# A hybrid attention and mixture-of-experts layer: stick and soft attention paired in TensorE's array, modulation summed as rows

**Profile.** How to read it: one execution, slowest core, us unless ns; L and a number is a source line. 1 busy time by engine, 2 the same in 40 slices (tenths; PEclk the granted TensorE clock), 3 DMA queues, 4 the chain that set the end, 5 groups by cost and what they waited for, 6 DMA issues and landing times.

```text
span 1615.7 us, 33623 instructions
## 1 busy us (share of the span) xinstructions
PE 1494.4 (92%) x13714; PEld 780.9 (48%) x13714; DVE 392.2 (24%) x596; ACT 398.0 (25%) x657; POOL 181.2 (11%) x305
## 2 busy tenths in 40 slices
PE   2999999999998999999989889898898999999973
PEld 2788766668886344444334333343333343443431
DVE  6854143333458311010011000100001101010105
ACT  4422366764224111111111111111111111120111
POOL 2000011100021111111101110101001111010103
PEclk9999799999998999999999999999999999999997
DMA  9875177723277889999999999999999999999956
GB/s 347 327 272 182 53 238 245 259 85 105 78 290 284 325 330 378 399 405 401 402 404 407 395 406 408 405 400 402 405 405 416 406 404 416 406 418 403 387 212 260
DMA packets 121780, 531.94 MB, mean 329 GB/s; under 512 B 18721, under 2 KB 29913, under 8 KB 85441
## 3 DMA queue, kind: packets, MB, share of 16 engines
q1 hardware_dynamic: 94640, 459.32, 72.0%
q0 software_dynamic: 14096, 60.49, 11.0%
q10 hardware_dynamic: 12978, 11.17, 2.0%
HBM read 514.78 MB, written 44.45 MB: 346 GB/s over the span
## 4 chain that ended last, share of the span: by engine, by line
PE 76%; DMA 15%; SPq 3%; DVE 2%; ACT 1%; issue 1%; ACTq 0%; POOL 0%; DVEq 0%; POOLq 0%
PE ps L1939 28%; PE ps L1967 15%; DMA ring_b<-in_w_e 13%; PE ps L1627 7%; PE ps L1629 6%; PE ps L1628 6%; SPq L551 3%; PE ps L1767 2%; PE ps L1981 2%; PE ps L1793 1%; PE ps L1721 1%; PE ps L1782 1%; PE ps L1922 1%; DMA raw<-in_w_ada 1%; PE ps L1989 1%
## 5 line engine op out<-in xcount | busy, mean ns | idle before, releaser
L1939 PE MATMUL ps<-raw,xT_e 128*32 128x512 f32 x2720 | 303.0, 594 | 24.3 <-DMA raw<-in_w_e 24.2
L1967 PE MATMUL ps<-ring_d,hidT 128*32 128x256 f32 x5440 | 303.8, 382 | 2.3 <-DMA ring_d<-in_w_e 2.2
L1967 PEld LDWEIGHTS ps<-ring_d,hidT 128*32 128x32 f32 x5440 | 173.3, 110 | 126.0 <-issue 10.9
L1540 DVE TENSOR_SCALAR gate_c<-ps 128x512 f32<-128x512 f32 (+2 forms) x32 | 27.7, 867 | 844.0 <-PE ps L1939 844.0
L1009 ACT ACTIVATE xT_e<-ps,mod_col,scale_c 128x64 f32<-128x64 f32 (+2 forms) x256 | 83.8, 431 | 598.7 <-PE ps L1981 598.7
L1939 PEld LDWEIGHTS ps<-raw,xT_e 128*32 128x32 f32 x2720 | 82.9, 110 | 226.6 <-issue 180.0
L1939 PE MATMUL ps<-ring_b,xT_e 128*32 128x512 f32 x1408 | 159.0, 593 | 8.9 <-DMA ring_b<-in_w_e 8.9
L1939 PE MATMUL ps<-ring_c,xT_e 128*32 128x512 f32 x1312 | 148.3, 593 | 8.4 <-DMA ring_c<-in_w_e 8.4
L1627 PE MATMUL ps<-hT_hi,w_hi 128*128 128x512 f32 x256 | 103.4, 404 | 3.6 <-DVE hT_lo L1210 3.6
L731 POOL DMA_DIRECT2D brow<-bias_parts x64 | 34.9, 546 | 616.5 <-PE ps L1953 614.4
L1629 PE MATMUL ps<-hT_hi,w_lo 128*128 128x512 f32 x256 | 102.1, 399 | 0.0
(11 more groups left out here) (352 smaller groups left out, 1475.7 us busy)
## 6 DMA issues: line engine op xcount, KB each, us to landing
raw<-in_w_e SPq DMA_DIRECT2D x128, 1024.0 KB, 20.0
ring_d<-in_w_e SPq DMA_DIRECT2D x128, 1024.0 KB, 22.9
ring_b<-in_w_e SPq DMA_DIRECT2D x66, 1024.0 KB, 26.2
ring_c<-in_w_e SPq DMA_DIRECT2D x62, 1024.0 KB, 23.7
raw<-in_w_ada SPq DMA_DIRECT2D x24, 1024.0 KB, 7.9
raw<-in_w_in SPq DMA_DIRECT2D x12, 1024.0 KB, 6.3
raw<-in_w_gate SPq DMA_DIRECT2D x8, 1024.0 KB, 5.3
expert_rows<-y_out ACTq DMA_DIRECT2D x52, 96.0 KB, 8.0
```

The costliest lines, as they stand in the source:

```text
L1939: ins = mm(ps[LANE * g:LANE * g + LANE, u, :], xT_e[:, c_, LANE * u:LANE * u + LANE], w[:, :, g * 256:(g + 1) * 256], start=False, stop=la ...
L1967: ins = mm(ps[LANE * g:LANE * g + LANE, 4 + u // 2, u % 2 * 256:u % 2 * 256 + 256], h_k[:, 2 * u + k % 2, LANE * (k // 2):LANE * (k // 2) ...
```

**Old kernel.**

| what | value |
|---|---|
| three runs | 1621.88, 1622.19, 1622.35 us (median 1622.19) |
| profiled execution, own time | 1617.28 us |
| its span | 1615.7 us |
| TensorE, weight loads, VectorE, ScalarE busy | 92%, 48%, 24%, 25% of the span |
| attention stage | 177.3 to 359.1 us |
| granted TensorE clock, mean | 0.974 |

**Computes.**

```
mod = (c @ w_ada + b_ada)                        # 6 vectors of 1024: sh_m sc_m gt_m sh_f sc_f gt_f
h = rms_norm(x, g_pre_mix) * (1 + sc_m) + sh_m
q_sb, k_sb, v_sb, q_ca, k_ca, v_ca = split(h @ w_in, 6)      # 8 heads of 64 each
# stick-breaking attention, for key s < query t:
z = q_sb @ k_sb.T / 8 ;  sp = softplus(z)
between = sum of sp over the keys between s and t
o_sb = exp(log_sigmoid(z) - between) @ v_sb
# band attention with a relative bias (512 tokens: all earlier chunks of 64 are in the band)
o_ca = softmax(q_ca @ k_ca.T / 8 + bias[rel]) @ v_ca
g_sb, g_ca = split(sigmoid(h @ w_gate + b_gate), 2)
x = x + gt_m * rms_norm((g_sb * (o_sb @ w_sb) + g_ca * (o_ca @ w_ca)) @ w_out, g_post_mix)
h2 = rms_norm(x, g_pre_ffn) * (1 + sc_f) + sh_f
x = x + gt_f * rms_norm(top-4-of-32 experts of h2, g_post_ffn)
```

**Patch.**

1. Modulation: the 32 products with a column of ones become 16 products whose stationary operand `one_col` has 32 columns, one of them ones, and whose moving operand is 256 columns of `mod_acc`; they go to four column groups of the array and leave the 4096 numbers as rows. ScalarE copies them as `mod_row` and stores them by two transfers; `mod_col` is loaded from there by a transposing transfer during head 0. The product that turned `mod_col` is gone.
2. Scores: `scores(h)` issues stick scores of head h and soft scores of head h ^ 1 (the other of the pair) in turn, on different 64 rows of the array, then the four masks. It waits for `a_ok` and also for `pT_ok`.
3. Weighted sums: `attend(h)` issues soft and stick products in turn, on different 64 columns.
4. The copy `pT` moves from ScalarE to VectorE, behind the turns. The gate's bias of head h-1 comes first in VectorE's list of head h, the maxima before the softplus sum; the lower parts are in two halves. The gate weights' lower parts move: behind the division in heads 2 and 5, before the softplus sum in head 4.
5. ScalarE copies the outputs of h-1 behind the row exponentials. Table loads are written by hand: one set that has both exponential and logarithm for all heads, and six others at changes of stage.
6. Buffers: `soft`, `sp` and `sp_lo` share one buffer; `pT` has its own.

The core of the diff:

```diff
-            for n in range(4 * KT):
-                ins = mm(ps[:, 3, n:n + 1], mod_acc[:, 1 + n // (2 * KT), (n % (2 * KT)) * P:(n % (2 * KT) + 1) * P],
-                         ones[:, 0:1], start=True, stop=True, skip_group_check=True)
-            ins.then_inc(mod_out, 1)
+            for r, half in ((0, 0), (0, 1), (1, 0), (1, 1)):
+                for g in range(LANES):
+                    n, cols = (2 * g + r) * S, slice(half * S // 2, (half + 1) * S // 2)
+                    ins = mm(ps[LANE * g:LANE * g + LANE, 3, cols], one_col[:, r, :],
+                             mod_acc[:, 1 + n // CW, n % CW:n % CW + S][:, cols], start=r == half == 0, stop=r == 1,
+                             skip_group_check=True)
+                    if r == half == 1:
+                        ins.then_inc(mod_out, 1)
...
+            def scores(h):
+                r = slice(DH * (h % 2), DH * (h % 2) + DH)
+                c, p = slice(DH - r.start, 2 * DH - r.start), h // 2
+                def stick_scores(i):
+                    a, n = SOFF[i], SWID[i]
+                    return mm(psf[:, a:a + n], k_sb[r, p, i * P:(i + 1) * P], q_sb[r, p, i * P:S],
+                              start=i < 3, stop=False, skip_group_check=True)
+                def soft_scores(i):
+                    a, n = 1536 + QOFF[i], QWID[i]
+                    return mm(psf[:, a:a + n], q_ca[c, p, i * P:(i + 1) * P], k_ca[c, p, 0:n],
+                              start=i > 0, stop=True, skip_group_check=True)
+                if h >= 1:
+                    pe.wait_ge(a_ok, h)
+                    pe.wait_ge(pT_ok, h)
+                else:
+                    pe.wait_ge(proj_taken, N_PROJ)
+                    pe.wait_ge(mod_taken, 1)
+                for i in range(NT):
+                    stick_scores(i)
+                    ins = soft_scores(NT - 1 - i)
+                ins.then_inc(zc_ok, 1)
+                for i in range(NT):
+                    ins = mm(psf[:, SOFF[i]:SOFF[i] + P], ident_b[:, :], mask_b[:, :], start=False, stop=False,
+                             skip_group_check=True)
+                ins.then_inc(zs_ok, 1)
+            def attend(h):
+                r, c, hc = DH * (h % 2), DH - DH * (h % 2), h ^ 1
+                pe.wait_ge(pT_ok, h + 1)
+                pe.wait_ge(a_ok, h + 1)
+                if h >= 1:
+                    pe.wait_ge(os_taken, h)
+                    pe.wait_ge(oc_taken, h)
+                for i in range(NT):
+                    soft_ = mm(ps[c:c + DH, 6, i * P:S], v_ca[:, i, hc * DH:(hc + 1) * DH],
+                               pT[:, SOFF[i]:SOFF[i] + SWID[i]], start=i == 0, stop=i == NT - 1,
+                               skip_group_check=True)
+                    stick_ = mm(ps[r:r + DH, 6, i * P:S], v_sb[:, i, h * DH:(h + 1) * DH],
+                                stick[:, SOFF[i]:SOFF[i] + SWID[i]], start=i == 0, stop=i == NT - 1,
+                                skip_group_check=True)
...
# VectorE, end of a head
-                dve.wait_ge(pre_ok, h + 1)
-                dve.tensor_scalar(gates_sb[:, h, :], ps[:, 7, :], bg_col[:, h:h + 1], None,
-                                  ALU.add).then_inc(pre_taken, 1)
+                if h in (2, 5):
+                    stream_one()
+                if h >= 1:
+                    dve.wait_ge(oc_ok, h)
+                dve.wait_ge(p_turned, h + 1)
+                dve.tensor_copy(pT[:, :], psf[:, 3 * 512:3 * 512 + SC]).then_inc(pT_ok, 1)
...
# ScalarE
-                act.wait_ge(p_turned, h + 1)
-                act.copy(pT[:, :], psf[:, 3 * 512:3 * 512 + SC]).then_inc(pT_ok, 1)
...
+            act.preload_act_table_set("natural_log_exp_and_others")
             for h in range(HEADS):
```

More of the change, by code:

```diff
@@ L391, in trunk_layer @@
         mod_out = sem("mod_out")
[L392 removed]
+        mod_col_in = sem("mod_col_in")
         mod_taken = sem("mod_taken")
@@ L1221, in _, with take_gate @@
             dve.wait_ge(bg_in, 16)
+            def take_gate(h):
+                dve.wait_ge(pre_ok, h + 1)
+                dve.tensor_scalar(gates_sb[:, h, :], ps[:, 7, :], bg_col[:, h:h + 1], None,
+                                  ALU.add).then_inc(pre_taken, 1)
             for h in range(HEADS):
-                if h in (2, 4, 5):
-                    stream_one()
                 if h >= 1:
[L1226 to L1229, removed]
-                                             op0=ALU.max, op1=ALU.add).then_inc(sp_ok, 1)
+                    take_gate(h - 1)
                 dve.wait_ge(zc_ok, h + 1)
                 dve.wait_ge(rel_masked, h + 1)
-                if h >= 1:
-                    dve.wait_ge(oc_ok, h)
                 for i in range(NT):
@@ L1242, in _ @@
                 dve.tensor_scalar(small[:, 84:88], small[:, 80:84], -1.0, None, ALU.mult).then_inc(zb_ok, 1)
-                dve.wait_ge(sp_hi_ok, 2 * h + 2)
-                dve.tensor_tensor(sp_lo[:, :], sp[:, :], sp_hi[:, :].bitcast(F32), ALU.subtract).then_inc(sp_lo_ok, 1)
+                if h == 4:
+                    stream_one()
+                if h >= 1:
+                    dve.wait_ge(stick_ok, h)
+                for n, half in enumerate(HALVES):
+                    dve.wait_ge(soft_ok, 2 * h + n + 1)
+                    dve.scalar_tensor_tensor(out=sp[:, half], in0=psf[:, half], scalar=0.0, in1=soft[:, half],
+                                             op0=ALU.max, op1=ALU.add).then_inc(sp_ok, 1)
+                for n, half in enumerate(HALVES):
+                    dve.wait_ge(sp_hi_ok, 2 * h + n + 1)
+                    dve.tensor_tensor(sp_lo[:, half], sp[:, half], sp_hi[:, half].bitcast(F32), ALU.subtract
+                                      ).then_inc(sp_lo_ok, 1)
                 dve.wait_ge(exp_ok, h + 1)
@@ L1760, in _ @@
+                if k1 == KT:
+                    ins.then_inc(pre_ok, 1)
+                    if b == 3:
+                        pe.wait_ge(pre_ok, h + 1)
+                        pe.sem_inc(chunk_used, 2)
             for h in range(HEADS):
-                r, p = slice(DH * (h % 2), DH * (h % 2) + DH), h // 2
+                scores(h)
                 if h >= 1:
-                    pe.wait_ge(a_ok, h)
-                for i in range(NT):
-                    a, n = SOFF[i], SWID[i]
-                    mm(psf[:, a:a + n], k_sb[r, p, i * P:(i + 1) * P], q_sb[r, p, i * P:S],
-                       start=i < 3, stop=False, skip_group_check=True)
-                    ins = mm(psf[:, a:a + P], ident_b[:, :], mask_b[:, :], start=False, stop=False,
-                             skip_group_check=True)
```

115 lines of the change are left out of this document (48 added, 67 removed).

**Effect.** The edit saved 3.0% of the run time.

The changed kernel took 1571.77 us (median of four runs, 1570.31 to 1575.45) against 1622.04 for the kernel before in the same comparison (1616.88 to 1622.35): a ratio of 0.9701, 95% interval 0.9675 to 0.9727. Run again later it took 1572.1 against 1616.34, ratio 0.9727 (0.9699 to 0.9755). The two intervals overlap; 44 to 50 us were saved, where 40 had been forecast and 1582 us.

The account below looks back on a forecast made before the run. Each attention head was taken to last as long as TensorE's products and one wait. The stage's 47.0 us gain less 6.8 for lower clock, 40.2 off the median 1622.2, gave 1582 us; range 1571 to 1604.

Parts of the forecast that it names:

- Modulation: Sums ahead of head 0: new products take 1.8 us, head 0 starts about 179.9, its successor at 194.9, 14.6 us saved.
- Scores paired over rows: Each head's stick and soft scores run together on halves of the array's rows: 2.9 us with masks, before 6.0.
- The rival of the rows: Scores: the halves of rows do not run together, 2.1 us in each of 8 heads, 17 us: 1599; chance 0.12.
- Weighted sums: Each head's soft and stick weighted sums, paired over column halves, fall from 3.86 to 2.4 us.
- The copy and the hole: VectorE's copy of the turned weights takes 1.48 us; TensorE's wait for it before the next scores becomes 1.6 us.
- The head: Time of one head at full clock: 2.9 + 2.4 + 5.7 + 2.7 + 1.1 + 1.6 = 16.4 us, before 19.6.
- The table loads "are worth nothing": ScalarE's table loads, 2.6 us a head, gain nothing in heads 1 to 7, with 1.5 us of slack under TensorE's work.
- The lower clock: Four odd heads keep a stretch at 1.2 GHz, 1.7 us each: 6.8 us taken off the saving.
- What passes to the end: The attention stage's saving reaches the kernel's end, since later loads wait for what TensorE and VectorE have consumed and move up.
- The baseline: Saving taken off the median of before, 1622.2 us, 4.9 above the profiled span's run, as drift hardly touches the stage.

Follow-up runs that it names:

- scores apart: Changed kernel with TensorE issuing the four stick scores of a head, then the four soft scores, not in turn; 1604.94 us, ratio 0.9927.
- second profile: Profile of the changed kernel run again unedited, as yardstick; 1572.1 us, ratio 0.9727.
- weighted sums apart: Changed kernel with weighted sums issued as before, four soft products and then four stick products; 1583.36 us, ratio 0.9794.
- the hole filled: Changed kernel with scores issued apart and the last 6 gate products of each head behind the turns; 1578.6 us, ratio 0.9748.
- the three kernels with split gates: Changed kernel with each head's last 6 gate products behind the turns, 1568.6 us; also pT copy shared by VectorE and ScalarE, 1563.64; that with 9 products, 1568.21.
- the copy twice: Changed kernel with VectorE copying the turned weights twice; 1590.37 us, ratio 0.9821.
- modulation rows alone: Kernel before with only the modulation sums as 16 products of 256 columns, stored as rows, mod_col loaded back; 1604.97 us against 1617.98, ratio 0.9925.
- the loads back: Changed kernel with two table loads put back into every head, ahead of the logarithms and of the row exponentials; 1595.36 us, ratio 0.9866.

**Why the prediction was right, and where it was not.**

The measured 1571.77 us lies in the range, but only 0.8 us above its lower end, and 10 us below the forecast. Little of these 10 us is mechanism. The profiled execution was expected at 1617.3 - 40.2 = 1577.1 and took 1575.45, 1.7 less. The other 8.6 are scatter of executions: the 4.9 us from before's profile to its median, which I added, and the 3.7 by which the profiled execution lies above the median of the changed kernel. Step by step:

- **Modulation.** 1.8 us forecast, 1.99 measured; head 0 forecast at 179.9, measured 179.88; head 1 at 194.9 (its terms add up to 194.8), measured 195.09. The edit alone gave 13 us, where 12 to 15 were expected of it.
- **Scores paired over rows.** 2.9 with masks; measured 213.11 to 215.80, 2.7. This was the step for which the trace of before had no row. The timeline shows it, and in the run with scores apart it is worth 1.6 us a head, not the 2.1 that the prediction gave its rival, since products in blocks still overlap at their seam. The rival of the rows is refuted. The Trainium skill's TensorEngine Tiling page (Key Properties) says that tiles of different rows work in parallel; this case's trace agrees, with starts 0.01 us apart and 2.4 us for both kinds.
- **Weighted sums.** 2.4 forecast, 2.3 measured; apart they cost 1.5 more.
- **The copy and the hole.** 1.48 and 1.6 forecast, 1.49 and 1.75 measured.
- **The head.** 16.4 forecast, 16.3 measured; heads 3 and 7 take 16.9. Left out of the sum were about 0.6 us in each of these two, of which 0.3 is the wait for TensorE's own last gate product; it stood in the view of waits of before as well. The other 0.3 is in busy time around it (14.84 against 14.58 us).
- **The table loads "are worth nothing".** This step failed. I compared ScalarE's chain with TensorE's cover only along softplus, where the slack was 1.5 us forecast and 1.15 measured, less than one load of 1.28. The chain of the row exponentials was not costed; it has 1.1 us of slack and would carry both loads. With them put back a head is 1.7 us longer and the kernel 23 us slower. So about half of what a head gains, 1.7 of 3.3 us, needs the loads gone. In before, with heads of 19.6 us, TensorE waited for neither chain by its view of waits, so there they lay under cover. That the forecast total held in spite of this step is luck: the change removes the loads as well.
- **The lower clock.** 6.8 us were deducted, four stretches of 1.7. Heads 1 and 4 had one, 1.7 us each: 3.4, and none in the second profile. This term was too large by 3.4; with the 1.2 us that heads 3 and 7 take more, and with heads and sums 0.1 us shorter than forecast, it makes all but 0.2 of the difference between 318.9 and 316.1 at the end of the heads.
- **What passes to the end.** All of it but 1.1 us.
- **The baseline.** The median of before that I subtracted from was itself at the slow end. In its later runs the kernel before took 1612.85 to 1623.45 us, and its mean clock goes with it: 1613.82 at 0.976, 1622.23 at 0.970. The changed kernel took 1570.09 at 0.984 and 1577.89 at 0.978. The two profiles differ by 41.8 us, the two comparisons by 50.3 and 44.2. I had read the 4.9 us between profile and median as drift that the change hardly touches; the clock of before's own heads is at least a part of it.

Not tried apart were the order of VectorE's list, the outputs' copies behind the row exponentials, the shared buffer, and the six table loads at changes of stage; the sum above leaves no room for a large effect of theirs, but no run shows that they have none.

**What decides on the clock.** This stays open. The rows of the changed kernel show where it falls: in head 1 it is 1.00 up to the end of the hole and 0.50 from the first scores on, until 198.7 us, and in head 4 likewise from 246.5 on.

```profile
193.50:195.00 1.50, 0.00 (x0) 0.00 (x0) 1.50 (x2) 0.06 (x1) 0.00 (x0) 1.00 0.00 0
195.50:198.50 3.00, 3.00 (x11) 1.65 (x9) 0.10 (x1) 0.00 (x0) 0.00 (x0) 0.50 0.89 262
```

The length of the hole alone does not decide: with a hole of 1.75 us two heads of the changed kernel fell in one execution and none in another, and none with the weighted sums apart; before, with 0.2, four fell. But with the same scores the longer hole had more low heads: four of seven instead of two and none with paired scores (3.3 against 1.75 us, clocks of 0.84 to 0.92), and four of seven at 0.78 to 0.84 instead of none with scores apart (1.75 against 0.5 us). Nor do half-array scores alone decide, since with the hole filled heads 1 to 7 are at 1.00; nor are they needed, as in head 0 of the three kernels with split gates and paired scores the clock fell around a wait ahead of the stick sums, which use the whole array (with scores apart it did not); before, with nothing paired, masks between the scores and hardly a hole, is a case that no run takes apart. These counts are of one execution each, and other executions of the same kernel had other mean clocks (0.980 to 0.984 with scores apart and the hole filled, 0.975 to 0.980 with the copy twice). The Trainium skill's page TensorE: Matmul & The Clock Gate (HAM oscillation) warns of idle gaps in a repeating loop, in an example whose gaps are longer than the hole here; these runs agree in part, most heads falling with the gap of 3.3 us and few or none with 1.75 and paired scores. Which of wait, half-array work and their order sets it, and why one head of a run falls and the next, with nearly the same instructions, does not, stays open.

**What to carry to other kernels.**

Two matrix products that each use half of the array are worth pairing, over rows as well as over columns, but only if their instructions alternate; issued in blocks they overlap at the seam alone. When TensorE's part of a loop is made shorter, cost every chain on the other engines against the new cover, and not only the one that was nearest before: work that was free may bind. And look at what stands around a stretch of half-used array or short products, since idleness beside it can cost twice, in time and in clock: the hole filled gave back 26 us where the scores were apart, and 3.5 where they were paired.

**What the runs showed of the hardware that was not expected.**

- Scores apart with a hole ahead of them cost 33 us, of which by the full-clock heads only about 13 (8 x 1.6) are the products themselves.
- Each further round of 64-row scores and a 128-row mask, a change there and back, costs about 0.3 us of TensorE's time (0.9 for three).
- The transposed load of `mod_col`, 4096 single elements, took 17.2 us to land, and the loads of the relative bias a median of 5.4 us (at most 8.8) instead of 3.0. With modulation rows alone the same transposed load took 6.4 us and the bias 3.0, so neither figure is the price of that load; both are higher where the heads are shorter. GpSimd waited up to 7.0 us for the bias; no other engine waited for either.
- A table load adds 1.28 us to ScalarE's list and no more: in the run with the loads back the logarithms start 2.59 us after the exponential (221.10 to 223.69), in the changed kernel 1.31 (217.17 to 218.48). There the set that is loaded is the one already in use; before, where the set changed, the same distance was 2.58 (296.95 to 299.53). The Trainium skill's page ScalarE: Activation LUTs (What ACT_TABLE_LOAD costs) gives 1.28 us for the load, with which the trace agrees, and some 2.7 with a drain for a switch to another set; no drain shows in either run, and the measurement decides.
